# Weight tiles beside the mixer's attention, given as halves to eight steps

## The diff under test

The filler list has one entry for each half of a tile, so eight entries and not four. In a step TensorE multiplies one half, ScalarE copies 256 columns and not 512, and each engine splits what becomes free through one half. The step `ahead`, computed from the length of the list, goes from 5 to 9.

```diff
+def half_col_to_T(e, pe, g, half, src, bank):
+
+    w = chunks_of(arrived(e, pe, g, half))
+    for k in range(KC):
+        mm = product(pe, e.ps[:, bank, span(half, SEQ)], cut(w, ALL, k, ALL), cut(src, ALL, k, ALL), k == 0, k == KC - 1)
+    mm.then_inc(*e.tile_done.one())
...
-    last_tile = max([g for g, _ in fillers], default=-1)
+    last_tile = max([g for g, _, _ in fillers], default=-1)
     DEPTH = min(3, n)
     ahead = min(len(fillers) + 1, n - 1) + beside.delay
...
-                    col_to_T(e, pe, fillers[step][0], hT, 7)
+                    g, half, _ = fillers[step]
+                    half_col_to_T(e, pe, g, half, hT, 7)
...
                 if step < len(fillers):
-                    g, dst = fillers[step]
-                    tile_after(e, act, g)
-                    act.activation(dst, e.ps[:, 7, :], ACT.Copy).then_inc(*filled.one())
+                    g, half, dst = fillers[step]
+                    heads_after(e, act, 2 * g + half)
+                    multiplied(e, act, g, half)
+                    act.activation(dst, e.ps[:, 7, span(half, SEQ)], ACT.Copy).then_inc(*filled.one())
...
                 if step < len(fillers):
-                    rests_before(e, dve, fillers[step][0] + 1)
+                    rests_after(e, dve, 2 * fillers[step][0] + fillers[step][1])
...
-                        fillers=[(FIRST["gates"] + n, m.ab[:, 2 * n + 2:2 * n + 4, :].rearrange("p m n -> p (m n)"))
-                                 for n in range(FILLERS, 7)], hT=e.hT, beside=front)
+                        fillers=[(FIRST["gates"] + n, half, m.ab[:, 2 * n + 2 + half, :])
+                                 for n in range(FILLERS, 7) for half in range(2)], hT=e.hT, beside=front)
```

## What the kernel has to compute

```python
def hybrid_mixer(h, w_in, ...):
    (q_n, k_c, v_c, k_s, v_s, k_w, v_w, g_nsa, q_f, k_f, v_f, f_logit,
     gate_a, gate_b) = split_cols(h @ w_in, IN_SPLITS)
    ...
    o_nsa = nsa_attention(...)          # softmax attention, three branches
    o_fox = forgetting_attention(...)   # softmax attention with a forget gate
    y = jax.nn.sigmoid(gate_a) * (o_nsa @ w_up_nsa) + jax.nn.sigmoid(gate_b) * (o_fox @ w_up_fox)
    return y @ w_out
```

## Where the time went without the edit

| | |
|---|---|
| median of 3 runs | 1523.21 us (1520.97 to 1532.89) |
| profiled execution | 1531.64 us, its span 1530.2 us |
| busy over the span | TensorE 1423.7 us (93%), VectorE 952.5 us (62%), ScalarE 713.3 us (47%) |
| granted TensorE clock, mean | 0.952 |

### One profiled run, no edit

One profiled execution on the slowest core, in us unless ns is written; L12 is line 12 of the kernel. 1 busy time (PEld: TensorE's weight loads), 2 busy tenths in 40 slices (PEclk: granted clock), 3 DMA queues, 4 the chain that ended last, 5 costly groups with the idle time before them and its releaser, 6 DMA issues. The chain is left out here.

```text
span 1530.2 us, 28913 instructions
## 1 busy us (share of the span) xinstructions
PE 1423.7 (93%) x12764; PEld 1364.3 (89%) x12764; DVE 952.5 (62%) x1307; ACT 713.3 (47%) x1096; POOL 7.1 (0%) x12
## 2 busy tenths in 40 slices
PE   7999999997799999999979987988999996889999
PEld 7999998796699899999979986778999984789999
DVE  4655575357775446666579864556666688466665
ACT  5444454145554445444438513335444464354443
POOL 0000000000000000000000010000000000000000
PEclk9999999988999999999989986999999997999999
DMA  6554545341144334555514400013555530244552
GB/s 255 211 198 169 191 161 183 139 182 56 71 181 163 111 138 159 200 193 189 197 55 169 166 2 30 29 38 128 197 189 188 199 138 1 111 148 184 194 192 84
DMA packets 32949, 221.43 MB, mean 145 GB/s; under 512 B 3855, under 2 KB 5263, under 8 KB 6584
## 3 DMA queue, kind: packets, MB, share of 16 engines
q1 hardware_dynamic: 31768, 218.51, 39.5%
q10 hardware_dynamic: 1056, 1.07, 0.2%
HBM read 218.49 MB, written 1.06 MB: 143 GB/s over the span
## 5 line engine op out<-in xcount | busy, mean ns | idle before, releaser
L302 DVE TENSOR_TENSOR tile_lo<-ring,tile_hi 128x1024 fp32r<-128x1024 f32 x396 | 476.4, 1223 | 341.5 <-ACT tile_hi L292 340.4
L292 ACT ACTIVATE tile_hi<-ring 128x1024 fp32r<-128x1024 f32 x396 | 408.2, 1054 | 303.2 <-PE ps L344 292.8
L342 PE MATMUL ps<-hT_hi,tile_hi 128*128 128x256 f32 x1664 | 476.9, 287 | 16.8 <-DVE hidden_lo L751 7.6
L343 PE MATMUL ps<-hT_lo,tile_hi 128*128 128x256 f32 x1664 | 472.8, 284 | 0.0
L344 PE MATMUL ps<-hT_hi,tile_lo 128*128 128x256 f32 x1664 | 472.7, 284 | 0.0
L342 PEld LDWEIGHTS ps<-hT_hi,tile_hi 128*128 128x128 f32 x1664 | 320.6, 193 | 23.7 <-issue 9.4
L343 PEld LDWEIGHTS ps<-hT_lo,tile_hi 128*128 128x128 f32 x1664 | 320.5, 193 | 0.0
L344 PEld LDWEIGHTS ps<-hT_hi,tile_lo 128*128 128x128 f32 x1664 | 320.2, 192 | 0.0
L342 PE MATMUL ps<-hidden_hi,tile_hi 128*128 128x256 f32 x864 | 239.5, 277 | 0.0
L343 PE MATMUL ps<-hidden_lo,tile_hi 128*128 128x256 f32 x864 | 239.5, 277 | 0.0
L344 PE MATMUL ps<-hidden_hi,tile_lo 128*128 128x256 f32 x864 | 239.4, 277 | 0.0
(11 more groups left out here) (461 smaller groups left out, 2137.5 us busy)
## 6 DMA issues: line engine op xcount, KB each, us to landing
ring<-stream SPq DMA_DIRECT2D x204, 1024.0 KB, 4.8
x_sb<-x SPq DMA_DIRECT2D x4, 256.0 KB, 4.0
bias<-f_dram ACTq DMA_DIRECT2D x1, 1024.0 KB, 7.3
squares<-mem SPq DMA_DIRECT2D x1, 1024.0 KB, 4.7
out<-x_sb SPq DMA_DIRECT2D x4, 256.0 KB, 2.2
const_sb<-const SPq DMA_DIRECT2D x1, 577.0 KB, 9.3
small_sb<-small SPq DMA_DIRECT2D x1, 493.5 KB, 9.5
cum<-g_tail SPq DMA_DIRECT2D x1, 128.0 KB
```

Source lines behind the costliest of these rows:

```text
L292: act.activation(e.w_hi[:, n % SPLIT, :], e.ring[:, tile % RING, span(n % 2, HALF)], ACT.Copy).then_inc(e.tile_hi.handle, 1)
L302: dve.tensor_tensor(e.w_lo[:, n % SPLIT, :], e.ring[:, CUT[n // 2] % RING, span(n % 2, HALF)], e.w_hi[:, n % SPLIT, :].bitcast(F32), ALU.s ...
L342: pe.matmul(out, left[0], right[0], start=start, stop=False)
L343: pe.matmul(out, left[0], right[1], start=False, stop=False)
```

## Expected

The prediction took a VectorE-ScalarE loop to pace the attention stage: splitting waits from 13.8 to 23.0 us, about 9.3 us more, less some 1 us of TensorE waits, so about 8.5 us more, 1531.7 us, range 1524 to 1541 us.

## Timing with the edit

Run time went up by 0.61%.

| | before | with the change |
|---|---|---|
| median of 20 runs each | 1529.01 us | 1536.72 us |
| ratio | | 1.0061, 95% interval 1.0043 to 1.0079 |
| profiled execution, and its span | 1531.64, 1530.2 us | 1539.33, 1538.0 us |
| attention stage in the profiled execution | 79.18 us | 88.43 us |

The kernel is slower, by 0.6%. The ratio with its interval means 6.6 to 12.1 us, with 9.3 us in the middle; the two medians lie 7.7 us apart. "Attention stage" here is the stretch from the scores of unit 0 on TensorE to the first gate scaling of the next stage on VectorE: 333.84 to 413.02 us before, 330.93 to 419.36 us after. It grew by 9.25 us, which lies inside the interval. (The two profiled executions differ by 7.8 us in span: the code ahead of the stage, the same in both, took 2.9 us less in the later one, and that behind it 1.5 us more.)

What follows compares the result with a forecast made beforehand.

Steps and rivals of the forecast that it cites:

- The loop between VectorE and ScalarE paces the stage: Attention stage: VectorE idles after its maximum until ScalarE's exponentials and high part end, 2.67 us at 128 keys, 3.09 at 256.
- The wait is paid for a step, not for a half: Attention steps that split: one wait per step, whether one low part follows (1.2 us) or two (2.36 us).
- Four waits of 2.67 us and four of 3.09 us, 23.0 us in all, 9.3 us more: Changed attention stage: eight splitting steps, four with 256 keys, wait 23.0 us against 13.8 us; VectorE about 9.3 us longer.
- Some 1 us would vanish in waits for TensorE at the later steps: Later attention steps: some 1 us of the added loop time may vanish in waits for TensorE, leaving about 8.5 us more.
- Rival: TensorE, busy in 20.12 of the first 20.2 us, paces the early steps, and the change gives back some 11 us: First three attention steps: four half tiles of about 2.8 us come off, kernel 1521 us; no chance of its own given.
- Rival: a low clock adds up to 11 us: Late attention stretch, clock 0.72: half tiles take up to 11 us more, near 1542 us; slower by over 1% got 0.16.

## Review

### Why the prediction was right, and its one small miss

The main cause: each half of a weight tile is split into a high part by ScalarE and a low part by VectorE. VectorE's low part waits for ScalarE's high part, which stands in program order behind the exponentials of the same step of the attention pipeline. That wait is paid once for each step that splits, and the change raised the number of such steps from five to eight. The wait grew from 13.8 to 23.0 us, the attention stage from 79.18 to 88.43 us, the kernel by 0.6%.

- *The loop between VectorE and ScalarE paces the stage.* Shown. VectorE's busy time stayed at 56.6 us; its idle time grew by 9.2 us, as much as this wait. With the high part made ahead of the exponentials the wait fell to 1.0 us and the stage to 68.4 us. ScalarE's own durations agree with the Trainium skill, "ScalarE: Activation LUTs", section "What ACT_TABLE_LOAD costs", which gives 186 ns + 0.833 ns per column for an activation with immediate scale and bias. From this an estimate for the 1024 columns of a high part is 1039 ns, and the trace has 1.04 us.
- *The wait is paid for a step, not for a half.* Shown. With the products left as halves in eight steps but the splits in four steps of two, the wait was 11.5 us. The stage didn't shrink as far as that: it took 83.3 us, as VectorE then waited 6.3 us more elsewhere, for scores and values of TensorE.
- *Four waits of 2.67 us and four of 3.09 us, 23.0 us in all, 9.3 us more.* Measured: 23.0 us, and 9.25 us for the stage.
- *Some 1 us would vanish in waits for TensorE at the later steps.* Two such waits of 0.9 and 0.4 us did vanish. But this term left out the waits for TensorE that the change would add, and so it missed: 0.6 us at the scores of the second of the attention's 12 units, and 0.63 us near the end of the stage came in their place. VectorE's idle time outside the splitting wait was 8.8 us before and 8.85 us after, so the net is nothing, and the stage grew by 9.25 and not by 8.5 us. The whole kernel can't tell these two apart: its medians lie 7.7 us apart, its interval is 6.6 to 12.1 us. The predicted time was lower than the measured one (1531.7 against 1536.72 us) for another reason: the kernel before took 1529.01 us in the longer series, 5.8 us more than the 1523.21 us of the three runs that the prediction started from.
- *Rival: TensorE, busy in 20.12 of the first 20.2 us, paces the early steps, and the change gives back some 11 us.* It fell. In the kernel before, VectorE's waits in those steps all named ScalarE's high part, and the scores of the second and third attention units lay ready 0.4 and 1.4 us before VectorE came to them; so a share of busy time near one didn't show what ended last. Nor does TensorE pace the changed stage: with seven eighths of the filler products left out it took 89.4 us.
- *Rival: a low clock adds up to 11 us.* The clock did fall, from 0.89 to 0.83 in the stage, but of the 11 us only 0.6 us shows: near the end the same 24 matmuls took 3.30 us at 0.62 and 2.67 us at 0.77, and VectorE's wait for them was 2.57 and not 1.94 us. The stage as a whole grew by as much as the splitting wait, and with a clock of 0.64 and few products it was as long.

The Trainium skill, "Perfetto Trace Analysis", section "Optimizing Scalar/DVE Operations", says that where these engines aren't full but cause bubbles on others, breaking up instructions may let work finish sooner. In this case the splits kept their size and were spread over more steps, and the traces show what that can cost: the same work (41.67 and 41.76 us on ScalarE), done in more visits, paid a fixed wait at each visit. With the high part moved ahead of the exponentials, where it had no such wait, the work in eight visits took a stage of 68.4 us, shorter than the 79.18 us before; whether whole tiles with the high part moved would be shorter still is not shown.

### What to carry to other kernels

Before spreading side work over more steps of a pipeline, count what one visit costs apart from the work: here it was 2.7 to 3.1 us for a low part of 1.2 us, because an in-order engine had put the work behind something that had only just become ready. Then look for a place in the step where the engine idles anyway and the operands are already there; moved to such a place, the same eight visits waited 1.0 us in all. Add up busy and idle time of the engine that paces the stage: if its busy time doesn't change, the difference of the two stages must be in its waits, line by line.

### What was not expected of the hardware

TensorE's granted clock changed by far more than the time of the stage did for it: it was 0.89 in the stage before, 0.83 with the change, 0.64 with most of the filler products left out, 0.95 where the stage was shortest. The stage with the clock of 0.64 was within 1 us of that with 0.83, as VectorE stood in eight waits for ScalarE in both, 23.4 and 23.0 us. What the fall from 0.89 to 0.83 cost shows only at the end of the stage, in one wait for TensorE that was 0.63 us longer.
